# The first norm of a decoder layer: the second tile scaled on ScalarE, halves turned crosswise, the projection waiting by halves

**Trace summary.** The page is one execution under the profiler, slowest core; times in us unless marked ns, Lnnn a source line. Parts: engine busy times, 40 slices in busy tenths (PEclk is TensorE's granted clock), DMA queues, the critical chain, the costliest instruction groups (busy, mean ns, idle before and its releaser), DMA issues.

```text
span 782.6 us, 10241 instructions
## 1 busy us (share of the span) xinstructions
PE 731.4 (93%) x4215; PEld 441.5 (56%) x4215; DVE 236.9 (30%) x568; ACT 125.1 (16%) x247; POOL 15.2 (2%) x35
## 2 busy tenths in 40 slices
PE   7999999999999999999999999999999689869985
PEld 6859954488888884554345344444444334343442
DVE  3537399651405013562112112211121111111111
ACT  2433001124214110211001101001011001000011
POOL 1022000000000000000000000000000000000000
PEclk9999999999999999999999999999999899989999
DMA  9962245354232692589999999999999999999994
GB/s 311 386 241 90 106 136 187 109 183 147 108 108 108 255 389 108 220 342 414 414 394 404 432 427 428 425 428 426 427 426 427 426 428 427 427 427 428 428 427 163
DMA packets 37807, 246.29 MB, mean 315 GB/s; under 512 B 4435, under 2 KB 6656, under 8 KB 25474
## 3 DMA queue, kind: packets, MB, share of 16 engines
q1 hardware_dynamic: 35362, 245.47, 77.3%
q10 hardware_dynamic: 2400, 0.17, 0.2%
HBM read 244.58 MB, written 1.05 MB: 314 GB/s over the span
## 4 chain that ended last, share of the span: by engine, by line
PE 74%; DMA 22%; ACT 1%; DVE 1%; issue 1%; POOL 0%; SPq 0%; POOLq 0%; DVEq 0%
PE ps L1318 18%; PE ps L1564 13%; DMA ring<-in_w_exp_in_dram 10%; PE ps L1330 9%; PE ps L1581 7%; DMA ring<-in_w_exp_out_dram 6%; DMA arena<-in_w_exp_in_dram 6%; PE ps L1342 5%; PE ps L1542 4%; PE ps L1619 4%; PE ps L1490 4%; PE ps L1361 2%; PE ps L1596 2%; PE ps L1614 1%; PE ps L1278 1%; PE ps L1507 1%
## 5 line engine op out<-in xcount | busy, mean ns | idle before, releaser
L1318 PE MATMUL ps<-xs_hT,ring 128*128 128x256 f32 x640 | 140.9, 380 | 1.3 <-DVE xs_hT L782 1.3
L1318 PEld LDWEIGHTS ps<-xs_hT,ring 128*128 128x128 f32 x640 | 120.8, 190 | 18.6 <-DVE xs_hT L782 1.6
L1564 PE MATMUL ps<-ring,arena 128*64 128x512 f32 x352 | 82.1, 613 | 3.7 <-DMA ring<-in_w_exp_in_dram 3.7
L1330 PE MATMUL ps<-ring,xs_hT 128*128 128x512 f32 x160 | 69.2, 592 | 0.0
L1564 PEld LDWEIGHTS ps<-ring,arena 128*64 128x64 f32 x352 | 28.3, 135 | 53.9 <-issue 50.8
L1206 DVE TENSOR_TENSOR arena<-arena,ps 128x256 f32<-128x256 f32 x20 | 12.2, 608 | 140.8 <-ACT arena L708 140.8
L1542 PEld LDWEIGHTS ps<-causal,arena 128*128 128x128 f32 x416 | 47.4, 192 | 8.4 <-issue 8.4
L1330 PEld LDWEIGHTS ps<-ring,xs_hT 128*128 128x128 f32 x160 | 30.2, 190 | 36.9 <-issue 36.8
L1564 PE MATMUL ps<-arena 128*64 128x512 f32 x208 | 49.0, 613 | 1.6 <-DMA arena<-in_w_exp_in_dram 1.6
L1542 PE MATMUL ps<-causal,arena 128*128 128x128 f32 x416 | 49.8, 278 | 0.0
L1619 PE MATMUL ps<-level_mask,chunk_keep 128*128 128x512 f32 x104 | 48.1, 605 | 1.0 <-DVE level_mask L1232 1.0
(11 more groups left out here) (239 smaller groups left out, 611.6 us busy)
## 6 DMA issues: line engine op xcount, KB each, us to landing
ring<-in_w_exp_in_dram SPq DMA_DIRECT2D x35, 2048.0 KB, 35.2
arena<-in_w_exp_in_dram SPq DMA_DIRECT2D x23, 2048.0 KB, 34.4
ring<-in_w_exp_out_dram SPq DMA_DIRECT2D x17, 2048.0 KB, 36.4
ring<-in_w_in_dram SPq DMA_DIRECT2D x14, 2048.0 KB, 10.1
arena<-in_w_exp_out_dram SPq DMA_DIRECT2D x12, 2048.0 KB, 35.1
xs_hT<-in_w_exp_in_dram SPq DMA_DIRECT2D x6, 2048.0 KB, 34.1
ring<-in_w_out_dram SPq DMA_DIRECT2D x2, 2048.0 KB, 8.2
xs_hT<-in_w_exp_out_dram SPq DMA_DIRECT2D x2, 2048.0 KB, 37.2
```

Source lines behind the costliest of these rows:

```text
L1318: last = mm(o[:, c * S2:(c + 1) * S2], w[:, k, c * P:(c + 1) * P], hT[:, k, :], start=k == 0, stop=k == KD - 1)
L1330: last = mm(o[:, a * W:(a + 1) * W], hT[:, k, a * P:(a + 1) * P], w[:, k, :], start=k == 0, stop=k == KD - 1)
L1564: last = mm(ps[f * CAP:(f + 1) * CAP, 6 + n % 2, :].rearrange("p (g q b) -> p g q b", g=2, b=2), xg[:, k, at_slot:at_slot + CAP], high_col ...
```

**Old kernel.**

| what | value |
|---|---|
| time, median of 3 runs | 782.42 us (781.52 to 784.04) |
| the profiled execution's own time | 784.35 us |
| its span in the profile | 782.6 us |
| TensorE (PE) busy | 731.4 us, 93% of the span |
| VectorE (DVE) busy | 236.9 us, 30% |
| ScalarE (ACT) busy | 125.1 us, 16% |
| DMA | 246.29 MB, mean 315 GB/s |
| chain of waits that ended last | PE 74%, DMA 22% |

**Computes.**

```python
def rms_norm(x, gain):
    xf = x.astype(jnp.float32)
    y = xf * lax.rsqrt(jnp.mean(xf * xf, axis=-1, keepdims=True) + RMS_EPS)
    return (y * gain.astype(jnp.float32)).astype(x.dtype)

def hybrid_mixer(h, w_in, ...):
    proj = h @ w_in                       # (256 x 1024) @ (1024 x 7680)
    aq, ak, av, hq, hf, hi, hg, ca, cb, gl = jnp.split(proj, offsets, axis=-1)
    ...                                   # attention, gated recurrence, convolution
    gates = jax.nn.sigmoid(gl + b_gate).reshape(B, S, N_BRANCH, D_MODEL)
    merged = gates[:, :, 0] * y_att + gates[:, :, 1] * y_rec + gates[:, :, 2] * y_conv
    return merged @ w_out

def reference(x, mix_norm_g, w_in, ...):
    for l in range(DEPTH):                # DEPTH = 1
        h = rms_norm(x, mix_norm_g[l])
        x = x + hybrid_mixer(h, w_in[l], ...)
        h = rms_norm(x, ffn_norm_g[l])
        x = x + hierarchical_moe(h, ...)  # 32 experts, top 2 of one group of 8
    return x
```

**Change tried.** A ScalarE loop now scales the second tile, VectorE the first, each in two halves, both after both reciprocals have been issued. TensorE turns, and VectorE takes, first the first half of both tiles, then the second half of both. The projection's first four k steps wait for the first halves alone, the others for the second halves. Of the five products of ones ahead of the turning one is left.

```diff
--- before.py
+++ after.py
@@ -188,7 +188,8 @@
         s_masks = sem("level_masks_ready")
         s_ssq = sem("square_sums_ready")
         s_root = sem("roots_ready")
-        s_h = sem("h_ready")
+        s_rstd = sem("x_scales_ready")
+        s_h = [sem(f"h_tile{a}_ready") for a in range(TT)]
         s_hT_ps = sem("hT_in_psum")
         s_hT = sem("hT_ready")
         s_vec_ps = sem("vectors_in_psum")
@@ -557,6 +558,10 @@
             for a in range(TT):
                 act.wait_ge(s_ms, a + 1)
                 nc.scalar.activation(col(X_ROOT, a), col(X_MS, a), ACT.Sqrt).then_inc(s_root, 1)
+            act.wait_ge(s_rstd, TT)
+            for half in range(2):
+                c = slice(half * D // 2, (half + 1) * D // 2)
+                nc.scalar.activation(h_tok[:, 1, c], xs[:, 1, c], ACT.Copy, scale=col(X_RSTD, 1)).then_inc(s_h[1], 1)
             act.wait_ge(s_lb0, 1)
             nc.scalar.activation(col(LB_EXP, 0, 4), col(LB_SHIFT, 0, 4), ACT.Exp).then_inc(s_lb1, 1)
 
@@ -750,21 +755,16 @@
 
             dve.wait_ge(s_pool, 4)
             v.tensor_tensor(idx_x, idx_s, idx_t, ALU.bitwise_xor).then_inc(s_masks, 1)
-            def scale_rows(to, a, rstd, done, order="x (k p) -> x k p"):
-                for half in range(2):
-                    c = slice(half * D // 2, (half + 1) * D // 2)
-                    v.tensor_scalar(to[:, a, c].rearrange("x (k p) -> x k p", p=P), xs[:, a, c].rearrange(order, p=P), rstd,
-                                    None, ALU.mult).then_inc(done, 1)
-
-
             for a in range(TT):
                 dve.wait_ge(s_ssq, a + 1)
                 v.tensor_scalar(col(X_MS, a), col(X_SSQ, a), 1.0 / D, RMS_EPS, ALU.mult, ALU.add).then_inc(s_ms, 1)
             for a in range(TT):
                 dve.wait_ge(s_root, a + 1)
-                s(v.reciprocal(col(X_RSTD, a), col(X_ROOT, a)))
-                ch.settle()
-                scale_rows(h_tok, a, col(X_RSTD, a), s_h)
+                v.reciprocal(col(X_RSTD, a), col(X_ROOT, a)).then_inc(s_rstd, 1)
+            dve.wait_ge(s_rstd, 1)
+            for half in range(2):
+                c = slice(half * D // 2, (half + 1) * D // 2)
+                v.tensor_scalar(h_tok[:, 0, c], xs[:, 0, c], col(X_RSTD, 0), None, ALU.mult).then_inc(s_h[0], 1)
             dve.wait_ge(s_vec_ps, 1)
             v.tensor_copy(vecT[:, MIXG:MIXG + 8], bank(0)[:, 0:8]).then_inc(s_vec, 1)
             dve.wait_ge(s_vec, 1)
@@ -774,17 +774,18 @@
                     return vecT[:, FFNG:FFNG + KD].rearrange("p (k c) -> p c k", c=2)[:, half, :]
                 return vecT[:, gain + 4 * half:gain + 4 * half + 4]
 
-            def take_turned(a, gain, turned, done, halves=(0, 1)):
+            def take_turned(a, gain, turned, done, halves=(0, 1), first=None):
 
                 for half in halves:
                     k = slice(4 * half, 4 * half + 4)
-                    dve.wait_ge(turned, 2 * a + half + 1)
+                    dve.wait_ge(turned, (2 * a + half if first is None else first) + 1)
                     v.tensor_tensor(hT[:, k, a * P:(a + 1) * P], bank(4 + 2 * a + half).rearrange("p (k t) -> p k t", t=P),
                                     gain_of(gain, half).unsqueeze(2).broadcast_to([P, 4, P]),
                                     ALU.mult).then_inc(done, 1)
 
-            for a in range(TT):
-                take_turned(a, MIXG, s_hT_ps, s_hT)
+            for half in range(2):
+                for a in range(TT):
+                    take_turned(a, MIXG, s_hT_ps, s_hT, (half,), TT * half + a)
 
             dve.wait_ge(s_const, 6)
             for i in range(8):
@@ -1281,20 +1282,20 @@
             pe.wait_ge(s_gain, 16)
             tr(bank(0)[:, 0:8], vec_rows[MIXG:MIXG + 8, :], ident[0:8, 0:8]).then_inc(s_vec_ps, 1)
 
-            def turn(a, src, ready, done, halves=(0, 1)):
+            def turn(a, src, ready, done, halves=(0, 1), before=None):
 
                 for k in [4 * half + i for half in halves for i in range(4)]:
                     if k % 4 == 0:
-                        pe.wait_ge(ready, 2 * a + k // 4 + 1)
+                        pe.wait_ge(ready, (2 * a if before is None else before) + k // 4 + 1)
                     last = tr(bank(4 + 2 * a + k // 4)[:, (k % 4) * P:(k % 4 + 1) * P], src[:, a, k * P:(k + 1) * P],
                               ident[:])
                     if k % 4 == 3:
                         last.then_inc(done, 1)
 
-            keep_busy(5, 3)
-            for a in range(TT):
-                turn(a, h_tok, s_h, s_hT_ps)
-            pe.wait_ge(s_hT, 2 * TT)
+            keep_busy(1, 3)
+            for half in range(2):
+                for a in range(TT):
+                    turn(a, h_tok, s_h[a], s_hT_ps, (half,), 0)
 
             def begin(u):
                 if u == 0:
@@ -1315,6 +1316,8 @@
                         wait_landed(pe, l)
                     for c in (2 * half, 2 * half + 1):
                         for k in range(KD):
+                            if (l, c) == (0, 0) and k % 4 == 0:
+                                pe.wait_ge(s_hT, TT * (k // 4 + 1))
                             last = mm(o[:, c * S2:(c + 1) * S2], w[:, k, c * P:(c + 1) * P], hT[:, k, :],
                                       start=k == 0, stop=k == KD - 1)
                 if 1 in halves:
```

**Predicted.** Only the first projection's start on TensorE, released by the last VectorE copy, was taken to count. Earlier turning (1.0 us) plus the wait by halves (1.2) gave 2.2, taken as 2.0: 782.4 becomes 780.4 us, range 778.9 to 782.7.

**Outcome.**

| what | before | changed |
|---|---|---|
| time, median of 10 runs | 783.88 us (781.52 to 784.92) | 780.62 us (779.38 to 782.09) |
| profiled execution, own time | 784.35 us | 780.3 us |
| its span in the profile | 782.6 us | 778.6 us |

What follows compares the result with a forecast made beforehand.

Steps and rivals of the forecast that it cites:

- What bounds the start: First projection: the last of four VectorE copies releases it at 12.29 us; an earlier start carries through to the end.
- The earlier turning: Before the first projection: TensorE turns its first half at 8.2 us, first copy starts at 8.75; worth 1.0 us.
- The wait by halves: First projection: starts at 10.1 us on the first halves, reaches k = 4 at 11.9 without waiting; worth 1.2 us.
- ScalarE's halves: Scaling of the second tile: an estimated 0.6 us for a half, so halves ready at 8.3 and 8.9 us.
- The whole start: First projection: starts at 10.1 instead of 12.29 us, 2.2 us earlier, taken as 2.0 for handovers and first weights' landing.
- The rival: First projection: gap at 7.7 us delays TensorE's speed-up past forty or more passes, time 788 us; slower by over 0.3%: 0.07.

Runs made afterwards that it cites:

- The second comparison: The changed kernel, unaltered, run again in a second batch beside 23 executions of the kernel before: 781.56 us, ratio 0.9977 (0.9961 to 0.9992).

**Why the prediction was right.**

The main cause of the measured gain is that TensorE starts the first projection about 2 us earlier and doesn't give it back. Some 1.1 to 1.2 us of this come from letting the first four k steps begin when the first halves of both tiles are copied, some 0.8 from turning and copying earlier, which took ScalarE's help with the scaling and the removal of four ones products together. In the profiled pair the projection starts at 10.07 instead of 12.29 us, the lead is 2.25 us at the output projection (293.06 against 295.31) and 2.25 us at the last router logits. Over all executions, 22 of the changed kernel have a mean of 781.2 us and 67 of the one before a mean of 783.35, 2.15 us apart, give or take 0.5 by their scatter. The prediction was 780.4 us, 2.0 under 782.4. That the measured median of 780.62 lies so near to 780.4 is in part luck: the kernel before had a median of 782.42 in the three runs on which the forecast stood and 783.88 in ten, and twelve more executions of the changed kernel had a mean of 781.63 where the first ten had 780.69.

- What bounds the start. It said: the last of four VectorE copies releases the projection, and an earlier start is carried to the end, since TensorE is busy without gaps up to the experts and the full DMA queue behind waits for buffers that TensorE frees. Shown up to the second norm: the lead was 2.25 us at two places, and in all eight traces (of seven kernels) the output projection started 282.98 to 283.02 us after the first projection. Behind it, only the times speak: from the first gather to ScalarE's last copy the eight traces need 439.4 to 441.4 us, scatter as large as the gain, so no pair of traces can show it arriving at the end.
- The earlier turning, 1.0 us of the sum. The copies started 1.12 us earlier, but 0.26 of that is x landing earlier in that execution (roots ended at 7.23 against 7.49 us). With the wait by halves taken out of the changed kernel, the projection came 4.04 us after the roots, and before 4.80: worth 0.76 us. The term was too large because the sum had the first copy 0.55 us after the turning began, a time counted from the end of the ones passes at 9.21; the rows give 0.72 from the start of the turning (9.76 - 9.04), and the changed kernel took 0.78 (8.64 - 7.86). One ones product instead of five, alone, gave 0.35 us, because VectorE was still scaling.
- The wait by halves, 1.2 us of the sum. From the first copy to the projection the wait for all took 2.63 us and the wait by halves 1.43: 1.20 us. The order of halves put alone into the kernel before shortened this step from 2.53 to 1.43, 1.10 us, and brought 1.25 us in its times (0.4 to 2.2). No pass waited at k = 4, where the second halves are first needed, as foreseen: 32 passes in 7.14 us.
- ScalarE's halves at an estimated 0.6 us each. They took 0.67 (1.34 for two), without effect: TensorE reached them later.
- The whole start. Counted from the end of the roots, the changed kernel started the projection after 2.84 us in both of its traces, and before after 4.80: 1.96 us. The sum had 2.2, with 10.1 - 7.49 = 2.6 where 2.84 was measured, and an allowance of 0.2 for handovers and the landing of the weights brought it to 2.0. But the start of the kernel before doesn't hang on the roots alone. It came 3.08 us after the last ones pass (12.29 after 9.21), and 3.09 in the same kernel with products added at the second norm (11.77 after 8.68); with one ones product it came 4.42 us after the roots (11.94 after 7.52). So the change gains at least 4.42 - 2.84 = 1.6 us and more where the ones passes end late, as at 9.68 us in one trace: an estimate from these traces.
- The rival, that the gap left by the missing ones products delays TensorE's full speed into the projection. It didn't come about in the three traces of kernels with the whole change: 32 first passes in 7.14 us, as against 7.17 before, and already the sixteen turns took 1.97 us against 1.91.

The first comparison showed 3.1 us, over the forecast of 2.0 and with 2.0 just outside its interval of 2.2 to 4.1. What the sum left out is the clock behind the second norm. In the profiled execution of before, TensorE's granted clock was 0.50, its lower level of 1.2 GHz, for some 3 us, after waits for VectorE in which TensorE was busy for 0.66 and 0.52 of two windows of 1 us. The way from the last router logits to the first gather was 8.29 us with it and 7.16 without, 1.13 us. But the change doesn't prevent the drop: a second trace of the changed kernel had it as well (8.29 us), and of the six traces without extra products there three had it and three not. The second comparison gave 1.8 us (0.6 to 3.1). So the 1.1 us beyond the start were most likely the luck of ten runs; that both kernels meet the drop equally often is not shown. With products put into that wait neither of two traces had the drop, and the time fell by 0.9 us (0.1 to 1.6) in the kernel before and not measurably in the changed one.

At the end of the execution the drop goes with more than 1.13 us. From the first pass of the first projection to the end of the span, the three traces with it took 770.2 to 771.0 us and the five without 767.3 to 768.6, on average 2.4 us less (two of these five with products added). Why the difference grows behind the gather is not shown, and what the drop costs on average stays open.

The Trainium skill, on the page "TensorE: Matmul & The Clock Gate", section "What's actually happening", states that the slow clock is the default and that activity releases it, and that the moment of the change differs from run to run since the monitor isn't tied to the kernel's start. The traces agree on the moment: the ten ones passes ahead of the turning took 1.90 us in the kernel before, 1.38 us in it with products added at the second norm (identical up to there), and 2.37 us in it with the order of halves changed behind them, while the sixteen turns behind took 1.91 us in all three.

**What to carry to other kernels.**

Where one engine works without a gap for hundreds of us, price a change at its start by the time of its first real instruction, and expect that difference and no more at the end; check it at two later places of the chain. Two engines that hand over to each other must be relieved together: freeing TensorE alone gave 0.35 us here, freeing it and VectorE 0.76, and letting the consumer begin on the first half of the data 1.20 more. Below half a per cent, ten runs can err by half of the effect: count from an event inside the trace, make sure that both kernels really wait for it (before the change the start hung on the ones passes, behind it on the roots), and look whether both traces had the same clock.

**What the runs showed of the hardware that was not expected.**

- The granted clock in the profile reads 1.00 in the first 12 us of every trace. Yet with the order of halves changed alone, ones passes of 128 columns took 0.23 us each from 7.38 us on (ten in 2.30 in the chain of waits) and 0.12 later (ten in 1.20 at 333.78 us, same trace). The pace of like instructions tells more about the first microseconds than the clock row.
- TensorE's granted clock fell to 0.50 at 329 us though the engine had worked without a gap until 326 us: router logits of 36 columns, two products of 32, four turns and waits of up to 0.8 us were all that stood between. Other executions with the same work there kept 1.00.
- The landing of x moved the second tile's square between 5.51 and 6.26 us from one execution to the next, a third of the whole gain.
- The first weights landed at 10.11 us in one trace, beyond the 10.07 at which the changed kernel had begun in another: a still earlier norm would wait for them.
